# Chunked delta rule: subtracting each level of a triangular inverse on VectorE, and transposing by products with the identity

## The diff under test

Before, the strictly triangular matrix had the identity added, the mask of each level held 1 on the diagonal and -1 in the blocks, and so `z` gave the whole of the next inverse, which ScalarE copied from PSUM. After, the identity is not added and the masks hold only 1 in the blocks, so `z` gives the new blocks alone, and VectorE subtracts them from the inverse in SBUF. Level 0 gets a subtraction from the identity behind its transpose. The transposes `x`, four 128x128 operations each, become products with a 64x64 identity, sixteen of 64x64 for even levels and eight with 128 output rows for odd ones, with a result over two PSUM banks; the banks of `v`, `x` and `z` turn in one circle of three pairs. The diagonal matrix of `Gc`, one VectorE operation, becomes eight ScalarE operations in two groups.

```diff
         def pe_x(e, name, Xt):
-            for t in ps.take(name, (next(bank_turn["turned"]),)):
-                e.wait_ge(*t)
+            wide(e, name)
+            if name[-1] % 2 == 0:
+                for b in range(4):
+                    for p, j in ((0, 0), (1, 1), (0, 1), (1, 0)):
+                        m = e.matmul(ps.two(name)[halves(j), 512 * p + 64 * b:512 * p + 64 * b + 64],
+                                     Xt[halves(p), 2 * b + j, :], C("i64")[halves(p), :], start=True, stop=True)
+                m.then_inc(*acc(name))
+                return
             for b in range(4):
-                m = e.transpose(ps[name][:, 128 * b:128 * b + 128], heads(Xt[:, 2 * b:2 * b + 2, :]), C("ident"))
+                for p in range(2):
+                    m = e.matmul(ps.two(name)[:, 512 * p + 64 * b:512 * p + 64 * b + 64],
+                                 heads(Xt[halves(p), 2 * b:2 * b + 2, :]), C("i64")[halves(p), :], start=True, stop=True)
             m.then_inc(*acc(name))
...
-            bank_turn.update(wide=cycle((0, 2)), turned=cycle((4, 5)), narrow=cycle((6, 7)))
+            bank_turn.update(wide=cycle((0, 2, 4)), narrow=cycle((6, 7)))
...
             if step == "g":
-                e.wait_ge(*dve["D", s])
+                e.wait_ge(*(act["D", s] if s else dve["D", s]))
...
         def dve_step(e, s, step):
             elif step == "A":
-                e.tensor_tensor(A, A, rowb(bet, s), ALU.mult).then_inc(*dve())
-                e.wait_ge(*dve.prev())
-                e.tensor_tensor(A, A, i64b, ALU.add).then_inc(*dve(("A", s)))
+                e.tensor_tensor(A, A, rowb(bet, s), ALU.mult).then_inc(*dve(("A", s)))
             elif step == "first":
-                e.transpose(heads(Xt), heads(V)).then_inc(*dve(("Xt", s, 0)))
+                e.transpose(heads(Xt), heads(V)).then_inc(*dve(("vt", s)))
+                e.wait_ge(*dve.prev())
+                e.tensor_tensor(Xt, i64b, Xt, ALU.subtract).then_inc(*dve(("Xt", s, 0)))
-            elif step == "D0" and s < LAST:
-                e.wait_ge(*dve["differences", s])
-                e.tensor_tensor(sD, i64b, rowb(Gc, s + 1), ALU.mult).then_inc(*dve(("D", s + 1)))
+            elif step[0] == "z":
+                l = int(step[1])
+                e.wait_ge(*acc["z", s, l])
+                e.tensor_tensor(by_parity(Xt), by_parity(Xt), wide8(("z", s, l)), ALU.subtract).then_inc(*dve(("z", s, l)))
+                dve.also(("Xt", s, l))
...
         def act_step(e, s, step):
             elif step[0] == "v":
-                e.activation(by_way(tX[s % 2]), turned_by_way(("x", s, l - 1)), ACT.Copy).then_inc(*act(("x", s, l - 1)))
-            elif step[0] == "z":
-                e.wait_ge(*acc["z", s, l])
-                e.activation(by_parity(tXt[s % 3]), wide8(("z", s, l)), ACT.Copy).then_inc(*act(("z", s, l)))
-                act.also(("Xt", s, l))
+                e.activation(by_way(tX[s % 2]), wide8(("x", s, l - 1)), ACT.Copy).then_inc(*act(("x", s, l - 1)))
+            elif step in ("D0", "D1") and s < LAST:
+                if step == "D0":
+                    e.wait_ge(*dve["differences", s])
+                for x in range(4 * int(step[1]), 4 * int(step[1]) + 4):
+                    i = e.activation(sD[:, x, :], C("i64"), ACT.Copy, scale=Gc[:, s + 1, x:x + 1])
+                i.then_inc(*act(("D", s + 1)))
...
-    c["lvl"] = np.concatenate([np.where(r == v, 1.0, -1.0 * ((r // (2 * s) == v // (2 * s)) & (r // s != v // s)))
-                               for s in (1, 2, 4, 8, 16, 32)], 1)
+    c["lvl"] = np.concatenate([(r // (2 * s) == v // (2 * s)) & (r // s != v // s) for s in (1, 2, 4, 8, 16, 32)], 1)
```

More of the change, by code:

```diff
@@ L1510, in pe_x @@
         def pe_x(e, name, Xt):
-            for t in ps.take(name, (next(bank_turn["turned"]),)):
-                e.wait_ge(*t)
+            wide(e, name)
[6 more added lines that the diff above has]
+                return
             for b in range(4):
-                m = e.transpose(ps[name][:, 128 * b:128 * b + 128], heads(Xt[:, 2 * b:2 * b + 2, :]), C("ident"))
+                for p in range(2):
+                    m = e.matmul(ps.two(name)[:, 512 * p + 64 * b:512 * p + 64 * b + 64],
+                                 heads(Xt[halves(p), 2 * b:2 * b + 2, :]), C("i64")[halves(p), :], start=True, stop=True)
             m.then_inc(*acc(name))
-        def turned_by_way(name):
-            return ps[name].rearrange("p (b d v) -> p d b v", b=4, d=2)
         def pe_z(e, name, X, V):
@@ L1604, in pe_step @@
                 l = int(step[1])
-                e.wait_ge(*(act if l > 1 else dve)["Xt", s, l - 1])
+                e.wait_ge(*dve["Xt", s, l - 1])
                 pe_v(e, ("v", s, l), A, Xt)
@@ L1624, in pe_step @@
                 e.wait_ge(*dve["R", s])
-                e.wait_ge(*act["Xt", s, 5])
+                e.wait_ge(*dve["Xt", s, 5])
                 pe_heads(e, ("news", s), comp(tXt[s % 3]), comp(sR))
@@ L1746, in act_step @@
                 e.wait_ge(*acc["x", s, l - 1])
-                e.activation(by_way(tX[s % 2]), turned_by_way(("x", s, l - 1)), ACT.Copy).then_inc(*act(("x", s, l - 1)))
-            elif step[0] == "z":
-                l = int(step[1])
-                e.wait_ge(*acc["z", s, l])
-                e.activation(by_parity(tXt[s % 3]), wide8(("z", s, l)), ACT.Copy).then_inc(*act(("z", s, l)))
-                act.also(("Xt", s, l))
+                e.activation(by_way(tX[s % 2]), wide8(("x", s, l - 1)), ACT.Copy).then_inc(*act(("x", s, l - 1)))
[5 more added lines that the diff above has]
+                i.then_inc(*act(("D", s + 1)))
         def gpsimd_delta(e):
```

## What the kernel has to compute

```python
def gated_delta_chunked(q, k, v, g_log, beta, s0):
    G = jnp.cumsum(gc, axis=-1)
    diff = G[..., :, None] - G[..., None, :]
    dec_strict = jnp.where(strict, jnp.exp(jnp.where(strict, diff, 0.0)), 0.0)
    kk = jnp.einsum('bhnid,bhnjd->bhnij', kc, kc)
    t_mat = jnp.eye(CHUNK) + bc[..., :, None] * dec_strict * kk
    w_mat = lax.linalg.triangular_solve(t_mat, (bc * eG)[..., None] * kc, lower=True, unit_diagonal=True)
    u_v = lax.linalg.triangular_solve(t_mat, bc[..., None] * vc, lower=True, unit_diagonal=True)
    ...
    def step(S, xs):
        u = uv_c - w_c @ S
        o = qd_c @ S + intra_c @ u
        S = jnp.exp(gl_c) * S + kt_c.T @ u
        return S, o
```

## Where the time went without the edit

| what | before |
|---|---|
| time, median of 3 runs | 2516.64 us (2515.37 to 2516.65) |
| time of the profiled execution | 2516.65 us |
| its span | 2514.9 us |
| TensorE busy, whole span | 2419.8 us (96%) |
| VectorE busy, whole span | 1562.5 us (62%) |
| ScalarE busy, whole span | 968.0 us (38%) |
| mean granted clock of TensorE | 0.993 |

### Profiler output for the unedited kernel

The page is one execution under the profiler, slowest core; times in us unless marked ns, Lnnn a source line. Parts: engine busy times, 40 slices in busy tenths (PEclk is TensorE's granted clock), DMA queues, the critical chain, the costliest instruction groups (busy, mean ns, idle before and its releaser), DMA issues.

```text
span 2514.9 us, 42871 instructions
## 1 busy us (share of the span) xinstructions
PE 2419.8 (96%) x18140; PEld 1974.4 (79%) x18140; DVE 1562.5 (62%) x2420; ACT 968.0 (38%) x1602; POOL 115.1 (5%) x220
## 2 busy tenths in 40 slices
PE   6999888899999999999999999999999999999998
PEld 3787576688888888887768888888887767888887
DVE  4577677667677898745676556555554567744444
ACT  3555444442344332334553423131224355522323
POOL 0000011111000110000000000000000000000000
PEclk9999899999999999999999999999999999999999
DMA  7100100036634555210012133333331002222210
GB/s 294 68 1 1 36 4 4 4 127 236 251 121 152 207 209 198 84 47 34 34 36 83 68 107 128 134 126 132 103 143 46 34 34 101 101 101 101 101 67 34
DMA packets 32766, 244.69 MB, mean 97 GB/s; under 512 B 3680, under 2 KB 3840, under 8 KB 21568
## 3 DMA queue, kind: packets, MB, share of 16 engines
q1 hardware_dynamic: 12672, 167.97, 17.0%
q0 software_dynamic: 19904, 73.97, 9.5%
HBM read 239.83 MB, written 2.10 MB: 96 GB/s over the span
## 4 chain that ended last, share of the span: by engine, by line
PE 88%; DVE 7%; ACT 2%; issue 2%; DMA 1%; DVEq 0%; SPq 0%; ACTq 0%
PE ps L345 62%; PE ps L2438 2%; PE ps L2673 2%; PE ps L2701 1%; PE ps L2717 1%; PE ps L2719 1%; PE ps L2718 1%; PE ps L1506 1%; PE ps L1081 1%; PE ps L1514 1%; PE ps L1083 1%; PE ps L1525 1%; PE ps L1082 1%; PE ps L2686 1%; DMA raw<-in_w_ada 1%
## 5 line engine op out<-in xcount | busy, mean ns | idle before, releaser
L345 PE MATMUL ps<-hh,ws 128*128 128x512 f32 x3312 | 769.7, 391 | 4.6 <-DVE xT L1939 3.2
L345 PEld LDWEIGHTS ps<-hh,ws 128*128 128x128 f32 x3312 | 618.0, 188 | 136.6 <-issue 8.4
L326 ACT ACTIVATE ws<-raw 128x1024 fp32r<-128x1024 f32 x295 | 309.7, 1051 | 400.3 <-PE ps L345 380.3
L334 DVE TENSOR_TENSOR ws<-raw,ws 128x1024 fp32r<-128x1024 f32 x295 | 359.7, 1220 | 129.1 <-ACT ws L326 128.9
L345 PE MATMUL ps<-g,ws 128*128 128x512 f32 (+1 forms) x1560 | 355.8, 386 | 0.0
L345 PEld LDWEIGHTS ps<-g,ws 128*128 128x128 f32 x1560 | 287.5, 188 | 57.4
L345 PE MATMUL ps<-gg,ws 128*128 128x512 f32 x960 | 219.6, 389 | 0.0
L345 PEld LDWEIGHTS ps<-gg,ws 128*128 128x128 f32 x960 | 180.2, 188 | 37.4
L1939 DVE SCALAR_TENSOR_TENSOR xT<-ps,mods,xT 128x512 f32<-128x512 f32 x119 | 89.2, 750 | 170.2 <-PE ps L345 167.2
L2175 DVE TENSOR_TENSOR sq<-sq 128x512 f32<-128x512 f32 (+1 forms) x128 | 80.0, 625 | 127.0 <-ACT sq L2143 122.1
L2143 ACT ACTIVATE sq<-ps 128x512 f32<-128x512 f32 (+1 forms) x122 | 65.8, 540 | 238.4 <-PE ps L345 231.8
(11 more groups left out here) (417 smaller groups left out, 3385.7 us busy)
## 6 DMA issues: line engine op xcount, KB each, us to landing
raw<-in_w_m SPq DMA_DIRECT2D x32, 2048.0 KB, 8.0
raw<-in_w_ada POOLq DMA_DIRECT2D x80, 512.0 KB, 3.9
raw<-in_w_mlp SPq DMA_DIRECT2D x16, 2048.0 KB, 8.3
ar<-in_w_ada POOLq DMA_DIRECT2D x48, 512.0 KB, 3.9
raw<-in_w_in SPq DMA_DIRECT2D x8, 2048.0 KB, 8.1
raw<-in_w_mg SPq DMA_DIRECT2D x8, 1536.0 KB, 7.1
raw<-in_w_out SPq DMA_DIRECT2D x6, 2048.0 KB, 7.9
raw<-in_w SPq DMA_DIRECT2D x5, 2048.0 KB, 8.9
```

Source lines behind the costliest of these rows:

```text
L326: e.activation(w_of(n)[0], pieces[n][2], ACT.Copy).then_inc(*hi(n))
L334: e.tensor_tensor(l, pieces[n][2], h.bitcast(F32), ALU.subtract).then_inc(*lo(n))
L345: m = e.matmul(o, a, b, start=n == 0, stop=n == 3 * kt - 1)
```

## Timing with the edit

Change in run time: +1.2%.

The changed kernel took 2547.14 us (median of 4, 2542.37 to 2550.91) against 2516.64 us (with the run beside it a median of 4, 2515.37 to 2521.14): 1.0117 times as long, 95% interval 1.0095 to 1.0139. The span grew from 2514.9 to 2544.4 us, 29.5 us, and the growth of the stage covers that. The first VectorE operation of a chunk (the differences) marks its beginning; here it is before and after, with the duration and the first and last start of its twelve executions.

A forecast was written before the change was run, and what follows sets the result against it. No engine alone was taken to set the delta-rule stage's pace; VectorE's fixed order with a dense stretch per chunk did. Terms 0.69, 0.35 and 0.09 us, about 1.1 per chunk, 13 us for twelve, gave 2530 us, range 2519 to 2545.

The forecast's parts named there:

- The step that failed: In the delta-rule stage, four transpose records of 286 ns become 32 or 16 smaller overlapping ones, counted as no TensorE time.
- The subtractions on VectorE: Per chunk: dense stretch +0.69 us net, half the level-4 subtraction before the next mask 0.35, slower operation 0.09; about 1.1 us.
- The diagonal moved to ScalarE: Diagonal of Gc, one of two operations of 0.68 to 0.69 us that VectorE loses per chunk, counted as leaving its dense stretch.
- the sum for VectorE: Dense stretch loses two operations and gains three; with the level-4 subtraction and slower operation, about 1.1 us per chunk, 13 us.
- The other side: All five level subtractions fall into VectorE's idle time, dense stretch 0.68 us shorter per chunk, 2508 us; faster had chance 0.09.

## Afterwards

### Why the direction was right and the size too small

**The main cause.** Of the 30.5 us that the change costs, where 13 were forecast, the larger part comes from the products that replace TensorE's transposes. Made alone in the kernel before, they cost 23.6 us; with the transposes put back in the changed kernel, 13.0 us of the loss were left. From the first chunk's beginning to the twelfth's, the stage grew by 20.1 us for the products alone, by 10.8 us for the rest of the change, and by 31.3 us for both.

**The step that failed** counted no TensorE time for the products, since the small records overlap as those of the other products do. They do overlap: 32 records load in 0.56 us, where four transposes took 0.42. But two things were left out. The two odd levels of each chunk have a wider form, 0.97 us of loads, that is 0.55 us more, 1.1 us per chunk. And the records are 128 per chunk in place of 20. The profile's chain of waits (what the last instruction waited for, followed back) holds 20.5 us before, and 31.8 us after, in which the engine waited for nothing that the profile shows (250 us around the stage). In the changed kernel 20.0 of these are pauses of TensorE of 0.6 to 1.8 us amid runs of small products, against 9.2 before.

**What the pauses are** can be read from the trace: TensorE waits for its next instructions. They come in packets of 16 KiB on a DMA queue. In the eight traces of this case, 92 of the 96 pauses of some 0.6 us and more on the chain of waits end 1.2 to 1.6 us after such a packet has landed, and 193 to 197 records into a run of 256 of TensorE's records, counted from the first. No two packets landed less than 3.1 us apart, however short the instructions were. In the eleven chunks 42 packets landed before and 51 after. The Trainium skill ("Runtime: NRT & Kernel Launch", section "Instruction fetch mechanics") states that an engine's instructions are refilled in blocks of 16 KiB, 256 instructions, and that the cost of crossing from one to the next is mostly hidden. The trace agrees on the blocks, 2.54 MB in 155 packets; in this stage the cost isn't hidden.

Whether the length of the loads or the number of the records counts for more is left open. With the products alone, TensorE's products were busy for 178.7 us of the eleven chunks in place of 173.5, and 22.8 us in place of 8.5 went to waiting for nothing that the profile shows; counted by its weight loads, it was 152.5 us busy in place of 136.3, and waited so for 33.4 us in place of 24.3. Its waits for other engines hardly changed (23.2 us in place of 21.9, or 36.4 in place of 41.1). That speaks against another part of this edit, the three pairs of PSUM banks that turn between the products: a bank that comes free late would show as such a wait.

Three further runs changed the length and the number of the records. Ordinary products of the transposes' own size, 40 records per chunk with loads of some 52 us in place of 23 (300 to 500 us), cost only 8.6 us in the kernel before, and the time without a visible wait shrank to 11 us: that kernel bears longer TensorE instructions better than more of them. In the changed kernel the two are exchanged for each other. With all levels in the small form (160 records) this time was 41 us and the kernel took 2545.6 us, no difference that the runs show. With all in the wide form (80 records) it was 13.5 us and the kernel took 2557.5 us; but the ten chunks behind the first took 206.0 us, against 206.8 in the changed kernel, and the loss lies in the first chunk and behind the stage, where the granted clock was lower.

**The subtractions on VectorE** were forecast at 1.1 us per chunk, 13 us. With the transposes put back, the change cost 13.0 us, and 0.98 us per chunk of the stage. The order of VectorE is how: from a chunk's differences to the next first mask it took 10.14 us with the transposes put back, against 8.64 before (medians of twelve chunks), and TensorE's wait ahead of the first product of a level, for the subtraction now and for ScalarE's copy before, grew from 7.1 to 18.3 us over eleven chunks.

**The diagonal moved to ScalarE** was counted as one operation less in VectorE's dense stretch. It bought nothing that the runs show: put back, the stage was 234.1 us long against 236.0. The trace has the reason: in its old place VectorE waits 0.54 us, until the key products end. So the sum for VectorE came out right with one of its terms wrong, which is luck in part: without that term it is 0.68 us more per chunk, some 21 us, and no run shows which other term was too high.

**The other side,** 2508 us if all subtractions fell into VectorE's idle time, didn't come. The idle time is there, but before the masks of the later levels; one subtraction falls into the dense stretch and one right ahead of it, one more is added behind the first transpose, and one more stands ahead of the next chunk's mask.

**A part of the loss may be the granted clock.** It was 0.988 to 0.992 over the runs of the changed kernel and 0.989 to 0.994 over those of the kernel before. In the profiled executions TensorE was granted the lower of its two levels (1.2 in place of 2.4 GHz) for 23.9 us of the eleven chunks after the change and for 10.2 us before; the kernel before had 6.8 us more of it right behind them. At most half of such time is lost, up to 7 us of the stage's 31.3. The cause doesn't hang on it: chunks behind the first that ran wholly at full clock took 17.67 us before, 18.65 with the transposes put back, 19.28 with the products alone and 20.36 with the whole change. The clock also spreads the times of one kernel: 2541.55 us at 0.994 and 2554.36 us at 0.986 with all products in the small form.

### What to carry to other kernels

Count TensorE's instructions as well as its busy time: where a stage consists of dense runs of small products, splitting one operation into many small ones costs even if they overlap, and the share of "issue" in the chain of waits hints at how near that limit is. Pauses that come at a fixed step in the count of an engine's instructions, behind a packet on the instruction queue, are waits for instructions. An operation taken from an engine shortens a dense stretch only if the next one's inputs are there by then, so look up when they end. And what replaces a cheap special form (a transpose here) should be sized from a row of the same shape; where there is none, the term needs a range and not a zero.

### What was not expected of the hardware

- Loads of a 64x128 tile took 198 ns each and 0.97 us for 16, where 64x64 tiles took 139 ns each and 0.56 us for 32: the form with half the records took 1.7 times as long.
- A 128x128 transpose is one record and loads in 0.42 us for four; an ordinary product of that size is two, and its loads took 191 ns each in place of 140.
- A ScalarE scaling of 128x64 took 336 ns, against 597 ns for a copy of eight times as many elements.
- TensorE stood still for 0.6 to 1.8 us amid runs of small products, 9 listed pieces around the stage before and 18 after. All 18 end 1.2 to 1.6 us behind the landing of a 16 KiB packet of instructions; the packets landed at least 3.1 us apart.
